# Two decoder layers with routed experts: four small reorderings where the expert stage hands over to the gate

### What does this kernel compute?

```python
def reference(x, p, ...):
    for i in range(DEPTH):                       # DEPTH = 2
        j = i // N_MIXERS
        if i % N_MIXERS == 0:
            mix = chunked_gmlp(x, ...)
        else:
            mix = dsa_attention(x, ...)
        x = _layer_norm(ALPHA * x + mix, ln1_g[i], ln1_b[i])
        ffn = hier_moe(x, r_wg[i], r_bg[i], r_we[i], r_be[i], e_w_in[i], e_w_out[i])
        x = _layer_norm(ALPHA * x + ffn, ln2_g[i], ln2_b[i])
        x = x + (p[i] @ ple_w[i]) * jax.nn.sigmoid(x @ ple_gw[i] + ple_gb[i])
    return x

def hier_moe(x, wg, bg, we, be, w_in, w_out):
    ...                                          # router: two experts of one group for each token
    for g in range(N_EGROUPS):                   # 4 groups of 8 experts
        h = jnp.einsum('td,edf->tef', xt, w_in_g[g])     # w_in: 32 x 1024 x 512
        a, b = jnp.split(h, 2, axis=-1)
        h = jax.nn.silu(a) * b * gate[:, g, :, None]
        out = out + jnp.einsum('tef,efd->td', h, w_out_g[g])   # w_out: 32 x 256 x 1024
    return out.reshape(bsz, seq, dm)
```

### What was edited?

It does four things, in both layers. The input matrix of the last expert comes in two transfers, contraction slices 0 to 3 and 4 to 7, and PE starts on the first four when the first has landed. The first reloaded tile comes in two transfers, one for each pick, and DVE adds the first pick when its transfer has landed. POOL reads the number of further blocks before its waits for the last scatters instead of behind them. And all four parts of gate matrix half 1 are split after `turned_high`/`turned_low` of tile 0; before, two parts came ahead of it, and on DVE the other two came behind `combine(1)`, which now comes last.

```diff
--- before.py
+++ after.py
@@ -361,6 +361,7 @@
         var_ready, rstd_ready, rl_used, sel_mask = (sem(n) for n in ("var_ready", "rstd_ready", "rl_used", "sel_mask"))
         lg_ps, lg_read, lg_max, p_exp, p_norm = (sem(n) for n in ("lg_ps", "lg_read", "lg_max", "p_exp", "p_norm"))
         out_done = sem("out_done")
+        rr_first, last_half = sem("rr_first"), sem("last_half")
...
@@ -449,7 +450,11 @@
 
                 n = WA_E[l] + tile_of(e)
                 slot_free(n - RING, wa_last, wa_used, WA_E)
-                sp.dma_start(wa[n % RING][:], e_w_in[l, e].rearrange(ROWS_IN, p=P)).then_inc(wa_full[n % RING], 16)
+                src, first = e_w_in[l, e].rearrange(ROWS_IN, p=P), 0
+                if e == NE - 1:
+                    first = KD // 2
+                    sp.dma_start(wa[n % RING][:, 0:first], src[:, 0:first]).then_inc(last_half, 16)
+                sp.dma_start(wa[n % RING][:, first:], src[:, first:]).then_inc(wa_full[n % RING], 16)
...
@@ -529,9 +534,12 @@
                         sp.nop()
                 sp.wait_ge(moe_done[l], 1)
                 y_view = y_rows.rearrange("(k t) d -> t k d", k=2)
+                sp.dma_start(RR[l][0][:, 0, :], y_rows[0:P]).then_inc(rr_first, 16)
+                sp.dma_start(RR[l][0][:, 1, :], y_rows[T:T + P]).then_inc(rr_full[0], 16)
                 for i in range(NT):
-                    sp.dma_start(RR[l][i], y_view[i * P:(i + 1) * P]).then_inc(rr_full[i], 16)
-                    if i == 0:
+                    if i:
+                        sp.dma_start(RR[l][i], y_view[i * P:(i + 1) * P]).then_inc(rr_full[i], 16)
+                    else:
                         load_wa(WA_GW[l] + 1, half(ple_gw[l], 1))
...
@@ -669,10 +677,10 @@
                     pool.wait_ge(yo_v[l], e + 1)
                     pool.sem_inc(passed, 1)
                     scatter(idx_row[:, e:e + 1], YO[e % RING], sc_done[e % RING])
+                pool.wait_ge(further_known, l + 1)
+                further = pool.value_load(meta[0:1, NOV:NOV + 1], min_val=0, max_val=NOV)
                 for s in range(RING):
                     pool.wait_ge(sc_done[s], 16 * NE // RING * (l + 1))
-                pool.wait_ge(further_known, l + 1)
-                further = pool.value_load(meta[0:1, NOV:NOV + 1], min_val=0, max_val=NOV)
                 with pool.If(further > 0):
...
@@ -926,9 +934,8 @@
                         act.nop()
 
                 name = "x2a" if l == 0 else "x2b"
-                weights_high("g", l, 1, range(PARTS // 2))
                 turned_high(name, 0, "g")
-                weights_high("g", l, 1, range(PARTS // 2, PARTS))
+                weights_high("g", l, 1)
...
@@ -1180,9 +1187,11 @@
-                def products_in(k, tile):
+                def products_in(k, tile, second_half=None):
 
                     for c in range(KD):
+                        if second_half is not None and c == KD // 2:
+                            pe.wait_ge(*second_half)
                         for n in range(2):
...
@@ -1237,12 +1246,15 @@
 
                         if aside is not None:
                             pe.wait_ge((aside2_full, aside_full)[aside], 32 * (l + 1))
+                        elif last:
+                            pe.wait_ge(last_half, 16 * (l + 1))
                         else:
                             pe.wait_ge(wa_full[na % RING], full_a)
...
-                        products_in(k, wa[na % RING] if aside is None else (O2A, OWA)[aside]).then_inc(wa_used, 1)
+                        products_in(k, wa[na % RING] if aside is None else (O2A, OWA)[aside],
+                                    (wa_full[na % RING], full_a) if last else None).then_inc(wa_used, 1)
...
@@ -1632,8 +1644,13 @@
 
                 def combine(i):
                     r, t = RR[l][i], X[:, i, :]
-                    dve.wait_ge(rr_full[i], 16 * (l + 1))
+                    if i == 0:
+                        dve.wait_ge(rr_first, 16 * (l + 1))
+                    else:
+                        dve.wait_ge(rr_full[i], 16 * (l + 1))
                     link(v.scalar_tensor_tensor(t, r[:, 0, :], gates[:, 0, i:i + 1], t, ALU.mult, ALU.add))
+                    if i == 0:
+                        dve.wait_ge(rr_full[0], 16 * (l + 1))
                     v.scalar_tensor_tensor(t, r[:, 1, :], gates[:, 1, i:i + 1], t, ALU.mult, ALU.add).then_inc(rr_used, 1)
...
@@ -1644,10 +1661,9 @@
 
                 dve.wait_ge(x_scaled, l + 1)
                 combine(0)
-                weights_low("g", l, 1, range(PARTS // 2))
                 turned_low(name, 0, "g")
+                weights_low("g", l, 1)
                 combine(1)
-                weights_low("g", l, 1, range(PARTS // 2, PARTS))
                 dve.wait_ge(gbb_loaded, 16 * (l + 1))
```

### What does the profiler show before the change?

How to read it: one execution, slowest core, us unless ns; L and a number is a source line. 1 busy time by engine, 2 the same in 40 slices (tenths; PEclk the granted TensorE clock), 3 DMA queues, 4 the chain that set the end, 5 groups by cost and what they waited for, 6 DMA issues and landing times.

```text
span 1148.2 us, 14823 instructions
## 1 busy us (share of the span) xinstructions
PE 976.9 (85%) x5700; PEld 655.9 (57%) x5700; DVE 459.5 (40%) x855; ACT 318.4 (28%) x570; POOL 238.1 (21%) x333
## 2 busy tenths in 40 slices
PE   7999982897979778897999988893698979878888
PEld 6886872544545334486868567783454544444376
DVE  3458645021111111874369967646121111111583
ACT  3423211221212222423361454320122212222521
POOL 1011112242323211154000000012242322221135
PEclk9999995899989999898999999996699999999999
DMA  9543029899999998536322300009899999999601
GB/s 347 184 133 129 38 108 400 323 384 394 385 384 392 386 406 318 220 114 209 110 74 74 110 1 1 19 37 377 311 387 387 384 386 392 386 388 407 258 37 55
DMA packets 62715, 282.39 MB, mean 246 GB/s; under 512 B 16064, under 2 KB 19264, under 8 KB 46272
## 3 DMA queue, kind: packets, MB, share of 16 engines
q1 hardware_dynamic: 44912, 254.85, 57.6%
q0 software_dynamic: 11424, 21.00, 5.7%
q10 hardware_dynamic: 6320, 5.71, 1.5%
HBM read 275.23 MB, written 23.07 MB: 260 GB/s over the span
## 4 chain that ended last, share of the span: by engine, by line
PE 57%; DMA 29%; DVE 8%; issue 2%; ACT 2%; POOL 1%; SPq 0%; POOLq 0%; DVEq 0%; ACTq 0%
DMA wa<-in_e_w_in 26%; PE ps L1187 10%; PE ps L1075 9%; PE ps L1077 9%; PE ps L1076 9%; PE ps L1201 5%; PE ps L1054 2%; PE ps L1179 2%; PE ps L1028 2%; DMA B<-x_rows,idx_tok 1%; PE ps L1061 1%; PE ps L1172 1%; PE ps L970 1%; POOL scale L583 1%; PE ps L1007 1%
## 5 line engine op out<-in xcount | busy, mean ns | idle before, releaser
L1187 PE MATMUL ps<-wa,XT 128*64 128x256 f32 x1920 | 243.5, 411 | 67.4 <-DMA wa<-in_e_w_in 65.0
L1187 PEld LDWEIGHTS ps<-wa,XT 128*64 128x64 f32 x1920 | 147.5, 148 | 183.2 <-DMA wa<-in_e_w_in 74.7
L1586 DVE TENSOR_TENSOR XT<-XT,ps 128x128 f32<-128x128 f32 x64 | 18.4, 287 | 378.0 <-ACT XT L864 378.0
L1201 PE MATMUL ps<-wb,XT 128*64 128x512 f32 x480 | 115.8, 604 | 0.0
L583 POOL TENSOR_TENSOR scale<-scale,minus_half 128x1 f32<-128x1 f32 x20 | 30.5, 1524 | 371.1 <-DVE scale L1519 371.1
L860 ACT ACTIVATE XT<-ps 128x256 f32<-128x256 f32 x64 | 24.6, 384 | 280.1 <-PE ps L1187 280.1
L1077 PE MATMUL ps<-wb_r,XT_r 128*128 128x512 f32 x256 | 101.4, 396 | 0.0
L1589 DVE COPY B<-ps 64x512 f32<-64x512 f32 x64 | 44.4, 694 | 77.0 <-PE ps L1201 77.0
L1511 DVE TENSOR_TENSOR wa_r<-wa,wb_r 128x1024 fp32r<-128x1024 f32 x56 | 66.3, 1219 | 18.1 <-ACT wb_r L760 17.9
L626 POOL DMA_INDIRECT y_rows<-B,sts x60 | 56.2, 937 | 49.4 <-POOL sts L657 48.4
L870 ACT ACTIVATE B<-ps 64x512 f32<-64x512 f32 x64 | 37.7, 589 | 95.5 <-PE ps L1201 95.5
(11 more groups left out here) (229 smaller groups left out, 1589.2 us busy)
## 6 DMA issues: line engine op xcount, KB each, us to landing
wa<-in_e_w_in SPq DMA_DIRECT2D x60, 2048.0 KB, 27.2
wb<-in_e_w_out SPq DMA_DIRECT2D x60, 1024.0 KB, 22.0
wa<-in_ple_gw SPq DMA_DIRECT2D x4, 2048.0 KB, 17.9
wa<-y_rows SPq DMA_DIRECT2D x8, 1024.0 KB, 12.9
wa<-in_a_w_in SPq DMA_DIRECT2D x3, 2048.0 KB, 19.2
wa<-in_b_w_in SPq DMA_DIRECT2D x3, 2048.0 KB, 7.9
wa<-in_a_w_out SPq DMA_DIRECT2D x2, 2048.0 KB, 8.4
x_rows<-C ACTq DMA_DIRECT2D x8, 512.0 KB, 2.8
```

The source lines that it names most:

```text
L1187: last = mm(ps[n * BLK:(n + 1) * BLK, 2 + k, 0:FF], XGT[k][:, c, :], tile[:, c, n * FF:(n + 1) * FF], start=(c == 0), stop=(c == KD - 1))
L1201: last = mm(ps[n * BLK:(n + 1) * BLK, 4 + 2 * k + n, :], HT[k][:, c, :], tile[:, c, n * BANK:(n + 1) * BANK], start=(c == 0), stop=(c == 1))
```

### What were the times without the change?

| | us |
|---|---|
| median of 3 runs | 1148.39 |
| lowest and highest run | 1146.82, 1152.11 |
| profiled execution, its own time | 1149.91 |
| span of the profiled execution | 1148.2 |
| PE busy in the span | 976.9 (85%) |
| DVE busy | 459.5 (40%) |
| ACT busy | 318.4 (28%) |
| mean granted TensorE clock | 0.935 |

### Faster or slower?

New time over old: 1.0082, so slower.

The changed kernel took 1157.67 us, median of 5 runs (1157.24 to 1160.3), against 1148.39 before: ratio 1.0082 (95% interval 1.0058 to 1.0106), 9.3 us slower. Its profiled span is 1155.4 us against 1148.2, so the two traces show 7.2 us of it. The mean granted clock went from 0.935 to 0.932.

What follows compares the result with a forecast made beforehand. Bound by each layer's chain from last expert matrix through PE, scatter and reload to DVE's tiles; -1.85 + 0.5 and -3.5 + 2.8, about -2 us, plus 1 for the clock: 1147.3 us, 8 in 10 between 1143.5 and 1151.5.

Steps and rivals of the forecast that it cites:

- Last expert in two transfers: At the last expert's input matrix, half of PE's matmuls run under the second transfer: 1.85 us less in each layer.
- First reload earlier by 1.2 us, read ahead by 0.4 us, in the second layer: Before tile 0's sum, first DVE pass about 1.2 us earlier, POOL's early read saves 0.4 us; no gain in first layer.
- the 3.5 us forecast for the three edits: Second layer: split matrix, split reload and early read together give 3.5 us; in the first only 1.85 us count.
- Loss by the order in the second layer: Four low parts (4.7 us) before `combine(1)` make tile 1 4.7 us later, DVE's later work about 2.4; loss 2.8 us.
- Loss by the order in the first layer: Behind tile 0, which had waited for DVE's parts there, the reordering loses only about 0.5 us.
- A second fall of the clock: PE waits longer for tile 1; a fall costs some 2 us per layer, half a chance in one: +1 us.
- The strongest way to the other side: Clock falls in both layers and delays of tile 1 pass in full to the end: 1152 us.

### Why was the prediction wrong?

It forecast 1147.3 us with 1143.5 to 1151.5, no change; measured were 1157.67 us, 9.3 us slower. The main cause is the new order of the gate matrix parts. With that edit alone the kernel took 1157.04 us, and with the three others alone 1146.49, against 1148.5 before. Four low parts of gate matrix half 1 on DVE (`weights_low`, 4.6 us) now stand ahead of the second tile's sum and normalization. Only one product stands in PE's program between the first tile and the transposes of the second. PE has done it by then and pauses for 3.25 and 3.61 us, and behind the pause the granted clock is at 1.2 instead of 2.4 GHz a second time in each layer. With two of the four parts put behind the second tile again, and nothing else, the kernel took 1150.07 us. With the pause filled by products whose result nobody reads, and nothing moved, it took 1151.23 us. So about 6.4 of the 11.2 us between the new and the old order (1157.67 less 1146.49) go with the empty pause and the clock, and about 4.7 with the delay itself. The new order of the parts on ACT was not tried without that on DVE; with it kept and DVE's two parts put back 3.6 us of the loss are left (1150.07 less 1146.49), and its share, if it has one, should lie within them.

Step by step:

- **Last expert in two transfers: 1.85 us less in each layer. Right in the first layer, not in the second.** The matmuls behind the landing went from 3.70 to 1.97 us. The last block of the first layer was finished 2.1 us earlier (its embedding products start at 455.89 against 458.03). In the second layer the last scatter took 4.82 us instead of 3.05, and landed 12.92 us behind the matrix instead of 12.87: the step left out that it might not shorten. In this layer it took 3.05 and 3.06 us in the two profiles with the matrix in one transfer, and 4.6 to 4.8 us in the four with two. The gate matrix's transfer was still under way while it ran (ACT got half 0 at 1078.06, and the scatter landed at 1078.67); that this held it back is likely and was not tested.
- **First reload earlier by 1.2 us, read ahead by 0.4 us, in the second layer. Right in size, but only part of it arrived.** The reload got shorter (4.80 to 3.64 us), and from the scatter's landing to the reload's issue it went from 1.30 to 0.61 us. But the step looked at the wait that ended last and not at the one just behind it. On DVE four low parts of gate matrix half 0 come before tile 0. Before, they ended 17.5 us behind the landing of the last expert matrix, and the reload landed 1.5 us later, at 19.0; in the changed kernel they ended at 17.9 and the reload landed at 17.2. From the landing of the matrix to the sum of tile 0 it is 19.07 us before and 17.94 changed. So of the 3.5 us forecast for the three edits in this layer 1.1 came. Half 0 doesn't land earlier because an expert's block is finished earlier: ACT starts on it 11.8 us after the last expert matrix landed in the kernel before (1072.57 less 1060.78), and 12.3 us after in the changed one (1078.06 less 1065.75). The Trainium skill, "DMA: Bandwidth & Descriptors", section "Queues, rings and completion order", says that each of the 16 engines takes a queue's descriptors in ring order; the two distances agree with that.
- **Loss by the order in the second layer, 2.8 us. Nearly right:** from the sum of tile 0 to that of tile 3 it is 37.11 us before and 40.54 after, 3.4 us with the second fall of the clock. With the pause filled, and so without that fall, it is 39.43, 2.3 us.
- **Loss by the order in the first layer, 0.5 us. This is the step that failed most:** 36.87 us before and 41.37 after, 4.5 us, and with the pause filled 39.61, still 2.7 us. The argument was that the turned tile 0 had waited for DVE's parts there, so moving them behind it would nearly pay for itself. But tile 0 still had to be transposed, which took PE 1.94 us at the low clock (1.06 before), and the low half of tile 0 came only 1.4 us earlier (475.38 against 476.78) while the sum of tile 1 came 3.1 us later (481.06 against 477.93). DVE alone would have made up for most of that: its next tile's low half was 0.9 us late. PE did not. From its first product to the transposes of tile 2 it needed 4.1 us more than before: 3.25 us of pause, 1.7 us of slow matmuls, less 0.84 us that it had waited for tile 2 before. It began its first product 1.4 us earlier and so came to tile 2 2.7 us late (501.92 against 499.23), and DVE, which waited 1.45 us for PE's third product, reached tile 3 2.45 us late.
- **A second fall of the clock: 2 us in a layer, half a chance in one, so 1 us in the sum. The mechanism was named; its chance was too low, and what came of it behind the stage was left out.** It came in both layers. With the pauses filled the way from the sum of tile 0 to that of tile 3 was 1.8 and 1.1 us shorter, and from the first layer's tile 3 to the first mixer output it was 2.4 us shorter as well. The Trainium skill, "TensorE: Matmul & The Clock Gate", section "HAM oscillation — how this bites in real kernels", describes a kernel whose matmul bursts are shorter than the waits between them, so that the clock falls in each wait and the slow start is paid again and again. The windows here agree on the second slow start: 1.00 behind the second tile's transposes before, 0.83 and 0.84 after, 1.00 again with the pause filled. They differ in that the product ahead of the pause was the longer one, 8.6 us against 3.25.
- **The strongest way to the other side, the clock falling in both layers and the delay of tile 1 passing in full to the end, was put at 1152 us.** The clock did fall in both layers, and most of the delay did pass (5.2 and 4.0 us at the sum of tile 1, 4.5 and 3.4 at that of tile 3); the time was 5.7 us above that. The forecast had no term for the 3.4 us lost behind the first layer's tile 3.

What isn't settled is those 3.4 us. Ahead of the attention's first transposes PE waits 3.33 us for POOL in every kernel, and the clock is low behind it. How long it stays low differs: over the 15 us there the granted clock was 0.77 before and with the old order, 0.66 in the changed kernel and 0.68 with the pause filled. The transposes took 1.21 us before and 1.83 changed, and this way is 1.8 us longer. What decides it was not tested.

The other part lies inside the attention. The two profiles with all four parts ahead of tile 1 and the pause left empty show a low clock in a stretch some 190 us behind the edit, where the kernel before has 1.00. Before and changed, the same work:

```profile
668.00:673.00 5.00, 3.03 (x18) 2.25 (x17) 3.02 (x18) 3.60 (x18) 0.00 (x0) 1.00 0.01 2
673.00:678.00 5.00, 4.12 (x29) 3.66 (x29) 4.02 (x20) 2.56 (x9) 0.00 (x0) 1.00 0.00 0
```

```profile
673.00:678.00 5.00, 3.03 (x16) 2.32 (x15) 3.02 (x15) 2.88 (x16) 0.00 (x0) 0.92 0.00 0
678.00:683.00 5.00, 4.12 (x18) 3.40 (x18) 2.35 (x12) 2.56 (x9) 0.00 (x0) 0.74 0.00 0
```

PE is busy for the same 3.03 and 4.12 us of five in both, after a stretch in which it was busy throughout. The profiles of the other four kernels (the one before among them) have 1.00 there. The stretch comes at another moment in each kernel, and that this decides is likely but was not tested; each kernel has one profile. It is 1.6 us of the 7.2 that the traces show.

### What carries over to other kernels?

When work is moved on an engine that feeds TensorE, ask how long TensorE will stand idle for the next tile and not only how much later the tile comes: pauses of 3.3 to 4.7 us ahead of the second tile, and one of 2.3 us, were followed by slow matmuls here, pauses of 1.3 to 1.7 us there were not. Filling the pause gave back 6.4 us, more than the 4.7 us that were left of the loss. Parts that nobody needs yet belong where their engine waits for another (here, while the tile is transposed), or behind the step that the others wait for. And before counting a shorter transfer as a gain, look at what stands ahead of its consumer in program order: here another wait, 1.5 us behind, took its place, and the scatter ahead of it grew by as much as had been gained.

### What did the runs show that was not expected?

- Adding 14 products of no use to each layer made a kernel 6.4 us faster (1157.67 to 1151.23 us).
- The clock fell after a pause of 3.25 us although ten matmuls at the upper level stood just before it, and the fall showed only after eight transposes had run at full speed (1.09 us) in the first layer; in the second layer the transposes themselves were slow (1.77 us).
- The last scatter of the second layer took 4.6 to 4.8 us instead of 3.05 in every profile in which its expert's matrix came in two transfers, and in the changed kernel this cancelled the 1.7 us gained on the matmuls.
- The granted clock differed in a stretch of unchanged work some 190 us behind the edit (0.74 and 0.84 instead of 1.00 over 5 us), in the two profiles of the new order with the pause left empty.
